# Output projection started behind the recurrence, left-hand tiles asked for at another place, row transfers merged, last tile normalized on VectorE

## The edit

- TensorE: the loop of the recurrence ends behind the last chunk; the sum of squares of the last block follows output tile 0, and goes to bank 3 instead of the ring of banks 0 and 1.
- SyncE: left-hand tiles 0 to 2 are asked for at step 46, behind the store of the last group's first block, instead of behind the store of the last block. The rows of a block come in 6 transfers for each direction instead of 8: two tiles share one transfer on the left-hand side.
- GpSimd: weight blocks 1 to 3 of `wv` are asked for only once the second residual tile has landed.
- The last tile of layer 1: VectorE subtracts the mean and multiplies by the weight, then multiplies by the reciprocal root and adds the bias, half by half, and each half is stored by itself; ScalarE's pass and GpSimd's two over it are gone.

```diff
--- before.py
+++ after.py
@@ -591,12 +591,12 @@
 
             def block_squares(g, blk):
                 e.wait_ge(*of("sq", g, blk))
-                b = ring((0, 1), "ssq", g, blk)
+                b = bank(3, "ssq", g, blk) if (g, blk) == (3, 2) else ring((0, 1), "ssq", g, blk)
                 for p in range(2):
                     m = e.matmul(b, cb16["ones"], sq[p], start=(p == 0), stop=(p == 1))
                 m.then_inc(*up("pe_scan", "ssq", g, blk))
 
-            for n in range(-13, 52):
+            for n in range(-13, 49):
                 a, st = n // 12 + 1, n % 12
                 if n >= 7 and n % 4 == 3:
                     block_squares((n - 7) // 12, (n - 7) % 12 // 4)
@@ -684,6 +684,8 @@
                 if c < NT:
                     e.wait_ge(*of("lt", c))
                     out_tile(0, c, (0, 1, 2))
+                if c == 0:
+                    block_squares(3, 2)
                 if 0 <= c - 2 < NT:
                     normalized_T(c - 2)
                 if 0 <= c - 3 < NT:
@@ -933,6 +935,8 @@
                 e.activation(lmv[k][:, 2:3], lmv[k][:, 1:2], AF.Ln, bias=eps_ln).then_inc(*up("act_ln", "lln", L_, c))
                 e.wait_ge(*of("lln", L_, c))
                 e.activation(lmv[k][:, 2:3], lmv[k][:, 2:3], AF.Exp, scale=-0.5).then_inc(*up("act_ln", "lrstd", L_, c))
+                if (L_, c) == (1, 11):
+                    return
                 e.wait_ge(*of("lnmr", L_, c))
                 if c >= 3 or L_:
                     if L_ == 0:
@@ -1386,10 +1390,22 @@
                     e.wait_ge(*of("read", ("sp", g, tb)))
                     e.wait_ge(*of("ugT", i))
                     e.tensor_tensor(V[:, tb * 4:tb * 4 + 4, g, :], gB[i % 2].rearrange("p (j i) -> p j i", j=4), ugT[i % 2].rearrange("p (j i) -> p j i", j=4), ALU.mult).then_inc(*up("dve_gmlp", "usg", g, tb))
-            for c in range(NT + 1):
-                if c < NT:
-                    residual(1, c)
+            for c in range(NT):
+                residual(1, c)
+                if c < NT - 1:
                     mean_rstd(1, c)
+
+            x, y, v = xt[11 % 3], xh[11 % 3], lmv[11 % 2]
+            e.wait_ge(*of("lnp", 1, "lng"))
+            e.wait_ge(*of("lnp", 1, "lnb"))
+            e.wait_ge(*of("lnout_g", 1, 8))
+            e.wait_ge(*of("lvar", 1, 11))
+            e.scalar_tensor_tensor(y, x, v[:, 0:1], lnp["lng"], ALU.subtract, ALU.mult).then_inc(*up("dve_out", "centred"))
+            e.wait_ge(*of("centred"))
+            e.wait_ge(*of("lrstd", 1, 11))
+            for nh in range(2):
+                sl = slice(nh * 512, (nh + 1) * 512)
+                e.scalar_tensor_tensor(x[:, sl], y[:, sl], v[:, 2:3], lnp["lnb"][:, sl], ALU.mult, ALU.add).then_inc(*up("dve_out", "lnhalf", nh))
 
 
         def gpsimd(e):
@@ -1555,6 +1571,7 @@
                     diagonal_d(1)
 
             e.wait_ge(*of("yo", 3, 2, 1))
+            e.wait_ge(*of("xt", 0, 1))
             for vb in range(1, 4):
                 e.dma_start(out=wv[vb], in_=kn(wv_d[vb], 8)).then_inc(*up("d_wv%d" % vb, "wv", vb, by=16))
             for p in range(2):
@@ -1582,7 +1599,7 @@
                     e.dma_start(out=wv[nh * 2 + h], in_=kn(wout_d[1][nh], 16)[:, h * 8:(h + 1) * 8, :]).then_inc(*up("d_outw%d%d" % (nh, h), "outw", 1, nh, h, by=16))
             for i in range(34, 47):
                 load(i)
-            for c in range(NT):
+            for c in range(NT - 1):
                 norm_weights(1, c)
 
 
@@ -1609,11 +1626,12 @@
                     e.wait_ge(*of("E", (B - 2) // 3, (B - 2) % 3 * 4 + 3))
                 for d in "fb":
                     src = rowD[2 * g + "fb".index(d)]
-                    for q in range(4):
-                        csl = slice((blk * 4 + q) * 128, (blk * 4 + q + 1) * 128)
-                        p0 = 64 * (q % 2)
-                        e.dma_start(out=rhs[d][p0:p0 + 3, B % 2, q // 2, :].rearrange("p (r i) -> p r i", r=4), in_=src.rearrange("(s r) t -> s r t", s=3)[:, :, csl]).then_inc(*up("d_row%s%d" % (d, B % 2), "rows_r", g, d, blk, q, by=16))
-                        e.dma_start(out=lhs[d][p0 + 3:p0 + 15, B % 2, q // 2, :], in_=src[:, csl]).then_inc(*up("d_row%s%d" % (d, B % 2), "rows", g, d, blk, by=16))
+                    for h in range(2):
+                        p0 = 64 * h
+                        for j in range(2):
+                            csl = slice((blk * 4 + 2 * j + h) * 128, (blk * 4 + 2 * j + h + 1) * 128)
+                            e.dma_start(out=rhs[d][p0:p0 + 3, B % 2, j, :].rearrange("p (r i) -> p r i", r=4), in_=src.rearrange("(s r) t -> s r t", s=3)[:, :, csl]).then_inc(*up("d_row%s%d" % (d, B % 2), "rows_r", g, d, blk, h, j, by=16))
+                        e.dma_start(out=lhs[d][p0 + 3:p0 + 15, B % 2, :, :], in_=src[:, blk * 512:(blk + 1) * 512].rearrange("x (j h i) -> x j h i", j=2, h=2)[:, :, h, :]).then_inc(*up("d_row%s%d" % (d, B % 2), "rows", g, d, blk, by=16))
 
             for ct in range(8 + LAG):
                 if ct < 8:
@@ -1663,8 +1681,21 @@
                     e.wait_ge(*of("h", g, 2 * s + 1))
                     e.dma_start(out=ho_d[d][s, g], in_=state_at(2 * s + 1)[:, "fb".index(d), :]).then_inc(*up("d_ho%s%d" % (d, s), "stored", g, d, s, by=16))
 
+            def lhs_in(c):
+                if c >= 3:
+                    e.wait_ge(*of("out", 0, c - 3, 1))
+                elif c == 0:
+                    e.wait_ge(*of("ub", 7))
+                if c % 4 == 0:
+                    for p in range(2):
+                        e.wait_ge(*of("ya", 3, c // 4, p))
+                e.dma_start(out=ltt[c % 3], in_=ltD[c]).then_inc(*up("d_lt%d" % (c % 3), "lt", c, by=16))
+
             for n in range(-12, 52):
                 a, st = n // 12 + 1, n % 12
+                if n == 46:
+                    for c in range(3):
+                        lhs_in(c)
                 if n == -12:
                     first_states(0)
                 elif st == 4 and 1 <= a < 4:
@@ -1697,16 +1728,6 @@
                         e.dma_start(out=lnp[nm], in_=rowb(nm + "0")).then_inc(*up("d_" + nm, "lnp", 0, nm, by=16))
 
 
-            def lhs_in(c):
-                if c >= 3:
-                    e.wait_ge(*of("out", 0, c - 3, 1))
-                elif c == 0:
-                    e.wait_ge(*of("ub", 7))
-                if c % 4 == 0:
-                    for p in range(2):
-                        e.wait_ge(*of("ya", 3, c // 4, p))
-                e.dma_start(out=ltt[c % 3], in_=ltD[c]).then_inc(*up("d_lt%d" % (c % 3), "lt", c, by=16))
-
             def residual_in(L_, c):
                 if c >= 3:
                     e.wait_ge(*of("x1s" if L_ == 0 else "y", c - 3))
@@ -1716,13 +1737,17 @@
                 e.dma_start(out=xt[c % 3], in_=src).then_inc(*up("d_xt%d" % (c % 3), "xt", L_, c, by=16))
 
             def tile_out(L_, c):
+                dst = (yout if L_ else x1D)[c * 128:(c + 1) * 128, :]
+                if (L_, c) == (1, 11):
+                    for nh in range(2):
+                        e.wait_ge(*of("lnhalf", nh))
+                        e.dma_start(out=dst[:, nh * 512:(nh + 1) * 512], in_=xt[c % 3][:, nh * 512:(nh + 1) * 512]).then_inc(*up("d_out%d" % (c % 3), "y", c, by=16))
+                    return
                 e.wait_ge(*of("lnout", L_, c))
-                dst = (yout if L_ else x1D)[c * 128:(c + 1) * 128, :]
                 e.dma_start(out=dst, in_=xt[c % 3]).then_inc(*up("d_out%d" % (c % 3), "y" if L_ else "x1s", c, by=16))
 
             for c in range(NT):
                 if c < 3:
-                    lhs_in(c)
                     if c == 0:
                         e.wait_ge(*of("yo", 3, 2, 1))
                     residual_in(0, c)
```

## What the kernel has to compute

```python
def even_layer(x, cond, h0f, h0b, p):            # layer 0
    shift, scale, gate = adaln(cond, p["ada_w"], p["ada_b"])
    proj = (x * (1 + scale) + shift) @ p["w_in"]
    ya, hf, hb = ssd_mixer(proj[..., :A_IN], h0f, h0b, p)      # the recurrence, chunks of 128
    yb = conformer_conv_mixer(proj[..., A_IN:], p)
    y = jnp.concatenate([ya, yb], axis=-1) @ p["w_out"]        # the output projection, 2048 -> 1024
    return layer_norm(ALPHA * x + gate * y, p["ln_g"], p["ln_b"]), hf, hb

# the end of ssd_mixer
    y = y.reshape(b, L, A_INNER) * jax.nn.silu(z)
    yg = y.reshape(b, L, A_GROUPS, A_INNER // A_GROUPS)
    yg = yg * lax.rsqrt(jnp.mean(jnp.square(yg), axis=-1, keepdims=True) + RMS_EPS)

def odd_layer(x, cond, p):                       # layer 1
    shift, scale, gate = adaln(cond, p["ada_w"], p["ada_b"])
    y = chunk_gmlp_mixer((x * (1 + scale) + shift) @ p["w_in"], p) @ p["w_out"]
    return layer_norm(ALPHA * x + gate * y, p["ln_g"], p["ln_b"])
```

## Where the time went without the edit

| what | value |
|---|---|
| median of 3 runs | 1338.31 us (1336.5 to 1339.9) |
| the profiled execution's own time | 1339.02 us |
| span of its slowest core (core 3) | 1337.4 us (the cores: 1319.1 to 1337.4) |
| TensorE busy | 1016.9 us (76%) |
| VectorE, ScalarE, GpSimd busy | 679.2, 476.6, 481.2 us |
| share of TensorE in the chain that ended last | 53% |
| the first matmul of the output projection of layer 0 | 838.55 us |

### Profiler output for the unedited kernel

The page is one execution under the profiler, slowest core; times in us unless marked ns, Lnnn a source line. Parts: engine busy times, 40 slices in busy tenths (PEclk is TensorE's granted clock), DMA queues, the critical chain, the costliest instruction groups (busy, mean ns, idle before and its releaser), DMA issues.

```text
span 1337.4 us, 18508 instructions; the slowest of 8 cores (1319.1 to 1337.4 us)
## 1 busy us (share of the span) xinstructions
PE 1016.9 (76%) x5747; PEld 493.7 (37%) x5747; DVE 679.2 (51%) x1025; ACT 476.6 (36%) x794; POOL 481.2 (36%) x412
## 2 busy tenths in 40 slices
PE   0577888967436787777777663698888899999994
PEld 0343444544112332333333221244344444444442
DVE  4343457432426544544554575265555655555675
ACT  2122333333245555456456543033334311111222
POOL 1018355353237346336423454142223000000475
PEclk9988999988578998898798755799999999999998
DMA  9958866797242210210202053942215953331242
GB/s 178 204 191 113 142 115 142 132 172 163 67 110 70 42 26 17 49 26 18 52 17 41 25 89 109 230 161 94 81 60 108 227 75 48 48 48 16 71 150 110
DMA packets 100733, 128.35 MB, mean 96 GB/s; under 512 B 42040, under 2 KB 83384, under 8 KB 96544
## 3 DMA queue, kind: packets, MB, share of 16 engines
q0 software_dynamic: 36032, 48.21, 24.5%
q1 hardware_dynamic: 64608, 78.98, 19.1%
HBM read 140.19 MB, written 35.18 MB: 131 GB/s over the span
## 4 chain that ended last, share of the span: by engine, by line
PE 53%; DVE 13%; DMA 10%; issue 10%; ACT 8%; POOL 4%; SPq 1%; DVEq 0%; POOLq 0%; ACTq 0%
PE ps L713 13%; PE ps L660 9%; PE ps L496 7%; PE ps L394 6%; PE ps L680 3%; PE ps L529 3%; DMA arena<-ada 3%; POOL arena L1415 2%; DMA arena<-cD 2%; DMA arena<-ltD 2%; DMA arena<-wxbc 2%; PE ps L556 2%; ACT ps L845 2%; PE ps L510 2%; PE ps L382 1%
## 5 line engine op out<-in xcount | busy, mean ns | idle before, releaser
L660 PE MATMUL ps<-arena 128*128 128x512 bf16 x768 | 176.1, 389 | 17.5 <-DMA arena<-ltD 17.5
L713 PE MATMUL ps<-arena 128*128 128x512 bf16 x768 | 175.2, 381 | 3.5 <-DVE arena L1373 3.5
L394 PE MATMUL ps<-arena 128*128 128x512 bf16 x576 | 134.6, 390 | 13.7 <-DVE arena L1106 8.6
L1569 POOL TENSOR_TENSOR arena<-arena 128x1024 f32<-128x1024 f32 x24 | 56.4, 2350 | 199.5 <-ACT arena L942 199.5
L496 PE MATMUL ps<-arena 128*128 128x512 bf16 x384 | 102.1, 425 | 33.3 <-DVE arena L1196 23.9
L1242 DVE SCALAR_TENSOR_TENSOR arena<-ps,arena 128x512 bf16<-128x512 f32 x96 | 61.9, 685 | 126.3 <-ACT ps L845 113.4
L660 PEld LDWEIGHTS ps<-arena 128*128 128x128 bf16 x768 | 76.6, 100 | 116.0 <-issue 29.0
L1415 POOL TENSOR_TENSOR arena<-arena 128x640 bf16<-128x640 f32 x64 | 84.5, 1372 | 81.3 <-PE ps L418 81.3
L713 PEld LDWEIGHTS ps<-arena 128*128 128x128 bf16 x768 | 72.9, 98 | 84.8 <-issue 5.8
L1495 POOL TENSOR_TENSOR arena<-arena 128x512 bf16<-128x512 bf16 x48 | 51.2, 1066 | 142.2 <-PE ps L588 136.1
L680 PE MATMUL ps<-arena 128*128 128x512 bf16 x384 | 89.1, 385 | 17.2 <-ACT arena L957 17.2
(11 more groups left out here) (192 smaller groups left out, 1751.7 us busy)
## 6 DMA issues: line engine op xcount, KB each, us to landing
arena<-ada POOLq DMA_DIRECT2D x12, 1024.0 KB, 13.3
arena<-xin SPq DMA_DIRECT2D x16, 512.0 KB, 9.7
arena<-wout POOLq DMA_DIRECT2D x8, 1024.0 KB, 11.9
arena<-wug POOLq DMA_DIRECT2D x16, 512.0 KB, 6.8
cD<-arena SPq DMA_DIRECT2D x8, 784.0 KB, 6.1
arena<-cD SPq DMA_DIRECT2D x8, 784.0 KB, 5.1
arena<-wbr POOLq DMA_DIRECT2D x8, 768.0 KB, 15.4
arena<-ltD SPq DMA_DIRECT2D x12, 512.0 KB, 4.9
```

The lines of the kernel that those rows point to most:

```text
L394: m = e.matmul(b, w[:, k, j * 128:(j + 1) * 128], hT[:, k, tb * 512:(tb + 1) * 512], start=(k == 0), stop=(k == 7))
L660: m = e.matmul(b, V[:, c, kt, :] if L_ else ltt[c % 3][:, kt, :], w[:, k, :], start=(kt == 0), stop=(kt == 15))
L713: m = e.matmul(b, w[:, k, (1 - j) * 128:(2 - j) * 128], hT[:, k, tb * 512:(tb + 1) * 512], start=(k == 0), stop=(k == 7))
L1569: e.tensor_tensor(xt[c % 3], xh[c % 3], lnp["lng"], ALU.mult).then_inc(*up("pool_ln", "lnout_g", L_, c))
```

## On the chip

New time over old: 0.9846, so faster.

The changed kernel took 1321.28 us against 1339.11 us (medians), a ratio of 0.9846 with a 95% interval of [0.9813, 0.9878]: 20.6 us less, between 16 and 25. The medians are of all executions, a disturbed one of 1397.29 us included, while every ratio here compares undisturbed ones alone, so a gain in us is worked out from the ratio and not from the two medians. The profiled execution was the shortest, 1314.59 us; its slowest core was core 4, with a span of 1313.0 us.

What follows compares the result with a forecast made beforehand. Where the change acts, TensorE was taken to be bounded by waits, not by work. Start of the output projection 18, rows 1 and last tile 4 sum to 23 us less, so 1315.5 us, between 1309 and 1325.

Steps and rivals of the forecast that it cites:

- Start of the output projection: Behind the recurrence, left-hand tiles asked for some 25 us sooner let TensorE start output tiles 0 and 1 early: 18 us.
- One reason: At output tile 1's second half: the first residual lands sooner, as weight blocks no longer compete; start at 840 to 841 us.
- All later work follows this start: Behind the output projection's start, all later work was to come sooner with it, keeping the 18 us.
- The rival that the prediction named: At the first value tile: late weights hold it up some 20 us, time stays at 1337 us; chance of the same 0.04.
- Rows: Row transfers in the recurrence: one TensorE wait of 5.54 us, four issues of 0.47 us fewer; taken as 1 us.
- Last tile: End of the kernel: VectorE's passes end near 1329.9 us, where GpSimd's last addition ended at 1334.18; 4 us.

## Looking back

### Why the time fell, and where the prediction held and missed

The predicted total held: 23 us less were forecast (1315.5 us, range 1309 to 1325), and measured were 1321.28 us and a ratio of 0.9846 [0.9813, 0.9878], 16 to 25 us less. But the step that all later work follows the earlier start of the output projection failed, and that the total came out near all the same owes something to luck.

**The main cause of the gain is the earlier request for the left-hand tiles.** Before, TensorE waited 9.59 us for the first and 7.66 us for the second, as they were asked for only behind the last block's store, together with residuals and weights. The kernel before with this request alone moved forward took 0.9936 [0.9912, 0.9961] of its time, 8.6 us less, and the part from the end of the recurrence to the gMLP stage fell from 236.8 to 227.5 us. The whole change brings it to 226.5. The next largest part is the last tile, 4.5 us. The forecast had the tiles asked for some 25 us sooner. Against the last matmul of the exponents it was 18 us (from 15.4 us behind it to 2.6 us ahead, means of 8 cores), and that was enough: TensorE no longer waits for tiles 0 to 2.

**Start of the output projection: forecast 18 us sooner, measured 20.5 us at the first value tile.** TensorE did what the forecast had: tile 0 and half of tile 1 run ahead, then a bank and the first residual bind. Two sizes were off. The squares were not held up: tile 0 ended as they became ready, since TensorE came to it straight from work and ran it at a mean granted clock of 0.97 (7.17 us), where before, behind 9.59 us of standing idle, it had 0.72 (9.80 us). And tile 1's second half started 18.0 us behind tile 0's start (834.11 less 816.07 us), where the forecast had 20 to 21. TensorE's new order, though it looks like the heart of the change, is worth some 1.5 us: put back alone, it left 228.0 us instead of 226.5 from the end of the recurrence to the gMLP stage, because the freed time went into waiting for a bank.

One reason was wrong. The first residual was to land sooner as the weight blocks, asked for later, no longer compete with it. It did come sooner, but by the tiles' earlier request: with that alone VectorE had it 20.4 us behind the last matmul of the exponents instead of 28.8, with the whole change 20.0 us, and with the wait ahead of the weights taken out of the changed kernel 20.3 us, so holding the weights back did next to nothing for it.

**"All later work follows this start" is the step that failed: 10.2 us of the 20.5 were given back within the next stage.** From the first value tile to the gMLP stage the kernel now takes 183.4 us, before 173.2. TensorE waits 11.90 us in the first value tile, before 1.95. The fourth residual shares a buffer with normalized tile 0 and may be loaded only once that tile is stored. Before, TensorE was late enough for it; now it isn't, and the store also falls among the three weight blocks, which are asked for at 834.77 us, 10 us ahead of it. With three buffers the fourth residual came only 7 to 9 us sooner, whatever TensorE gained (us behind the last matmul of the exponents, means of 8 cores; "reaches" is the start of VectorE's first instruction on it):

| kernel | first residual reaches VectorE | output tile 3 starts | first value tile starts | fourth residual reaches VectorE |
|---|---|---|---|---|
| before | 28.8 | 55.3 | 63.6 | 59.7 |
| the early request alone | 20.4 | 43.6 | 53.1 | 52.6 |
| whole change without the wait ahead of the weights | 20.3 | 43.8 | 53.6 | 52.1 |
| whole change | 20.0 | 34.3 | 43.1 | 50.7 |
| whole change and a fourth buffer | 20.0 | 34.4 | 43.1 | 39.4 |

The path that the forecast left out is first residual, normalized tile 0, its store, fourth residual. It came 9 us sooner, TensorE's start 20.5, and TensorE spends the difference waiting. Two runs show both halves of this. With a fourth buffer and all traffic as it was, the stage took 172.3 us and the kernel 0.9768 [0.9709, 0.9827] of the time before. With three of the four weight blocks not loaded the store landed in 4.29 us instead of 13.07, and the stage took 174.7 us.

The DMA share of the stretch of that store reads

```profile
q0 software_dynamic: 268, 1.92, 88.9%
q1 hardware_dynamic: 144, 0.52, 10.5%
```

(packets, MB, share of the 16 engines' time): nearly all of it went to GpSimd's queue, which carries the weights, while the store stood in SyncE's. The Trainium skill, DMA: Bandwidth & Descriptors, section "Queues, rings and completion order", says that a DMA engine takes turns between the queues that have work, a packet at a time. The trace agrees as far as it goes: packets of both queues were moved in the stretch, 268 and 144, and the store was not blocked, but took three times as long as without the three blocks.

**The rival that the prediction named, weights that land too late for the first value tile, did not happen.** What TensorE waited for was ScalarE emptying a bank, behind VectorE. The weights did harm by their traffic and not by their own lateness. The wait put in front of them is worth little. Without it the weights hold up the left-hand tile of output tile 3, for which TensorE then waits 8.52 us on one core; the first value tile starts 10.5 us later, and the stage behind it is 8.9 us shorter, 1.6 us in all.

**Rows: forecast 1 us, measured 0.6 us in the recurrence (385.9 to 385.3 us), and 0.2 us with the rows and the last tile alone.** Neither can be told from the spread: over six kernels with merged rows that stretch is 385.3 to 386.1 us, over two without 385.9 and 386.0. SyncE did save its four issues of some 0.47 us in a block, but the right-hand side still needs 8 issues of 0.69 us, and a wait for rows of 3.1 to 5.2 us is still there on five of the eight cores, as it was before on five (3.4 to 5.5 us).

**Last tile: forecast 4 us, measured 4.5 us** (10.7 to 6.2 us from the last sum of statistics to the end). VectorE's pass over the whole tile took 1.59 us and the two halves 1.42; ScalarE's pass and two GpSimd passes of 2.34 us are gone.

**The sum:** 20.5 less 10.2, with 4.5, 0.6 and 0.6 us in the rest, is 16.0 us, where the forecast had 23: its 18 us for the start are 10.3 once what was given back is taken off. The profiled executions differ by 19.2 us in the mean span of a core. The 3.1 us between lie ahead of the recurrence, and no run ties them to the change; whether the true gain is 16 or 20 us stays open. At 16 us the forecast was 7 us too high, and only the width of its range covers that.

### What to carry to other kernels

When work starts sooner, follow the new schedule at least one turn of every buffer ring further: the first wait may only move to the next buffer that has to be stored before it is filled again. Here that ring took back half of the 20.5 us by which the first value tile started sooner, and 4 KB per partition for a fourth buffer got it back. Large loads collide with whatever has to land beside them, here a left-hand tile if they are asked for early and a store if they are asked for late. Moving them only chose which of the two waits there was, so look for the buffer behind the wait before the loads are moved.

### What the runs showed of the hardware that was not expected

A store of 512 KB took 13.07 us (10.9 to 13.2 on the eight cores) while three weight blocks of 1 MB and 0.5 MB more, asked for 9 to 10 us ahead of it on another queue, were being loaded, and 4.29 us with the three blocks gone. A load of the same size just behind it took the same time with and without the blocks (5.88 and 5.84 us). It was asked for at 858.05 us, when the weights were nearly in: the last block landed 23.4 us behind its request near 836 us.

A wait that was removed from TensorE came with a higher clock too: the stretch from its first output matmul to the end of tile 2 ran at a mean granted clock of 0.77 before (34.48 us, with a wait of 7.66 us in it and one of 9.59 us ahead of it) and 0.88 after (29.93 us, with one wait of 6.85 us). The same 96 matmuls of three tiles, and little else, kept TensorE busy for 26.59 us before and 23.08 us after.
